# A convolution, pooling and mixture-of-experts block: the convolution norm with a bank per part, woven into the last projections, with pooled sums in halves, the zero fill moved and row counts at a tile's end

## The diff under test

- The norm's four quarters get a statistics bank each, and two root buffers in turn. The four channel groups are summed on VectorE as they come out of the convolution, so the mean is one matmul for each quarter. The orders of TensorE, ScalarE and VectorE around the last four projection units are new.
- Pooled windows of groups 2 and 3 in the second half of the sequence are summed and subtracted in halves of 512 columns, and their differences go to buffers of their own.
- The zero fill of the expert output buffer and of the row list is issued by GpSimd during the input projection, from a tile of 128 columns instead of 512.
- The output-weight pipeline and the row constants start earlier; the loads of mix tiles are issued one tile ahead, and the row constants' loads stand behind the second mix tile.
- In the mix stage a batch's row counts on TensorE, its placing on VectorE and its sending on GpSimd move to the end of a tile's work.

The diff; declarations, semaphore lists and smaller shifts of the same kind are left out.

```diff
...
@@ -53,6 +53,8 @@
 HT = SEQ // 2
+ZW = 128
+NFILL = 8
 SUB = 512
 NSUB = SEQ // SUB
 SPH = HT // SUB
@@ -60,6 +62,7 @@
 VW = NBLK + 1
 CONV_LEAD = 12
 PAIR0 = [(0, 0), (1, 0), (0, 1), (1, 1)]
+PARTS = [(2, 0), (3, 0), (2, 1), (3, 1)]
 PAIR_LAST = [(NM - 2, 0), (NM - 1, 0), (NM - 2, 1), (NM - 1, 1)]
@@ -92,13 +95,13 @@
             plan += block(m)
         last = [(half, m, s) for m, s in PAIR_LAST]
         if half:
-            plan += pooled(1, 0) + last[:2] + pooled(1, 1) + last[2:] + pooled(1, 2) + pooled(1, 3)
+            plan += pooled(1, 0) + last[:1] + pooled(1, 1) + last[1:] + pooled(1, 2) + pooled(1, 3)
         else:
             plan += pooled(0, 0) + last[:2] + pooled(0, 1) + last[2:]
     return plan
-def front_phase(nc, persist, ctx, w_ada, cols, w_in, conv_t, xT, pool_w, w_out, rows, wo_spill, row_spill, mix_spill):
+def front_phase(nc, persist, ctx, w_ada, cols, w_in, conv_t, xT, pool_w, w_out, rows, wo_spill, row_spill, mix_spill, list_dram, y_dram):
     f32, f32r = mybir.dt.float32, mybir.dt.float32r
...
@@ -148,15 +152,19 @@
     gu_col = sb("gu_col", [P, KD])
     bu_col = sb("bu_col", [P, KD])
     persist |= {"u_hi": u_hi, "u_lo": u_lo, "w_in_hi": w_hi, "w_in_lo": w_lo, "w_raw": w_raw}
+    d_part = lambda g, s: sig[:, s, :] if g == 2 else w_raw[:, 1].rearrange("p k n -> p (k n)")[:, s * SUB:(s + 1) * SUB]
+    root_of = lambda q: (root, v)[q % 2]
     wo_piece = lambda n: x_raw[:, n // 2].rearrange("p k n -> p (k n)")[:, n % 2 * PC:(n % 2 + 1) * PC]
     wo_part = lambda k: wo_piece(k % 2)
     wo_round = lambda k: wo_piece(2 + k % 2).bitcast(f32r)
-    row_of = lambda n: slots[:, 4 + n, :]
+    row_of = lambda n: slots[:, 4 + (n > 0), :]
+    b_row = slots[:, 6, :]
     ring = lambda n: slots[:, n % NRING, :]
     acc = lambda which: slots[:, NRING + which % NACC, :]
     t_buf = lambda i: slots[:, 2 * (i % 2):2 * (i % 2) + 2, :].rearrange("p a n -> p (a n)").rearrange(
         "p (j k n) -> p j k n", j=JP, k=2)
     yb_sb = lambda half, g: slots[:, (4 if half == 0 else 0) + g, :]
+    y_sum = slots[:, 6:8, :].rearrange("p a n -> p (a n)")
     mixo = lambda q: slots[:, 4 + 2 * (q % 2):6 + 2 * (q % 2), :].rearrange("p a n -> p (a n)").rearrange("p (g n) -> p g n", g=CG)
     ysq = lambda q: x_raw[:, q % 2].rearrange("p k n -> p (k n)").rearrange("p (g n) -> p g n", g=CG)
     y_of = lambda g: vT[:, g].rearrange("p j b -> p (j b)")[:, 0:SEQ]
...
@@ -291,16 +302,14 @@
         load_x(7)
         for mm in range(NM + 1, NM + 5):
             load_w(mm)
+        sp.wait_ge(yb_out[0], 16 * CG)
+        sp.dma_start(b_row, rows[ROW_BOUT:ROW_BOUT + 1, :].broadcast_to([P, D])).then_inc(b_row_in, 16)
         for g in range(CG):
             load_w(NM + 5 + 2 * g)
             for i in range(4 * g + 2, min(4 * g + 6, NT_PIECE)):
                 load_t(i)
             if g < CG - 1:
                 load_w(NM + 6 + 2 * g)
-        sp.wait_ge(b_mix_done, 1)
-        sp.wait_ge(part_taken, 6)
-        for n in range(3):
-            sp.dma_start(row_spill[n:n + 1, :], row_of(n)[0:1, :]).then_inc(row_out, 16)
     def scalar(act):
         def modulate(c):
...
@@ -359,12 +372,16 @@
             act.wait_ge(part_ps, n + 1)
             if n == 0:
                 act.wait_ge(yb_out[0], 16 * CG)
+            if n == 4:
+                act.wait_ge(row_out, 16)
             nc.scalar.activation(row_of(n // 2)[:, n % 2 * SUB:(n % 2 + 1) * SUB], mod_ps[:], ACT.Copy).then_inc(part_taken, 1)
+            if n in (3, 5):
+                act.wait_ge(part_taken, n + 1)
+                act.dma_start(row_spill[n // 2:n // 2 + 1, :], row_of(n // 2)[0:1, :]).then_inc(row_out, 16)
         def square(q):
             act.wait_ge(centered, q + 1)
             if q == 0:
-                act.wait_ge(b_mix_done, 1)
                 for n in range(2):
                     act.wait_ge(wo_out[n], 16 * KD)
             if q >= 2:
@@ -375,14 +392,17 @@
         def take_root(q):
             act.wait_ge(var_ready, q + 1)
-            if q:
-                act.wait_ge(normed, q)
-            nc.scalar.activation(root[:], stat_ps(2 * (q % 2) + 1), ACT.Sqrt, bias=eps_col[:, 0:1]).then_inc(root_ready, 1)
+            if q >= 2:
+                act.wait_ge(normed, q - 1)
+            nc.scalar.activation(root_of(q)[:], stat_ps(q), ACT.Sqrt, bias=eps_col[:, 0:1]).then_inc(root_ready, 1)
         def silu(q):
             act.wait_ge(normed, q + 1)
             if q == 0:
-                act.wait_ge(row_out, 48)
+                act.wait_ge(row_out, 32)
+                act.wait_ge(b_row_out, 16)
+            if q == 1:
+                act.wait_ge(mean_ready, NSUB)
             if q >= 2:
                 act.wait_ge(mix_out[q % 2], 32)
             for g in range(CG):
...
@@ -457,25 +477,29 @@
                 pool_in(0, 3, 1)
                 split_hi(NM + 1)
         pool_out(1, 0)
+        pool_in(1, 2, 0)
         square(0)
-        pool_in(1, 2, 0)
+        pool_out(1, 1)
         square(1)
         pool_in(1, 3, 0)
+        square(2)
         take_root(0)
+        square(3)
+        take_root(1)
+        pool_in(1, 2, 1)
         silu(0)
-        pool_out(1, 1)
-        square(2)
-        pool_in(1, 2, 1)
+        take_root(2)
+        take_root(3)
+        silu(1)
         pool_in(1, 3, 1)
-        take_root(1)
-        silu(1)
-        square(3)
         pool_out(1, 2)
-        take_root(2)
-        silu(2)
-        pool_out(1, 3)
-        take_root(3)
-        return lambda: silu(3)
+
+        def rest():
+            silu(2)
+            pool_out(1, 3)
+            silu(3)
+
+        return rest
     def vector(dve):
         chained = [0]
@@ -537,30 +561,48 @@
             dve.wait_ge(t_done, 4 * (g + 1))
             nc.vector.transpose(y_of(g).rearrange("p (b t) -> p b t", t=BL), cv_ps[:].rearrange("p j b -> p b j")).then_inc(y_done, 1)
+        def add_group(g):
+
+            dve.wait_ge(y_done, g + 1)
+            if g == 1:
+                dve.wait_ge(yb_out[0], 16 * CG)
+                dve.wait_ge(b_row_out, 16)
+            else:
+                dve.wait_ge(sum_done, g - 1)
+            before = y_of(0) if g == 1 else y_sum
+            if g < CG - 1:
+                nc.vector.tensor_tensor(out=y_sum, in0=before, in1=y_of(g), op=ALU.add).then_inc(sum_done, 1)
+            else:
+                for q in range(NSUB):
+                    at = slice(q * SUB, (q + 1) * SUB)
+                    nc.vector.tensor_tensor(out=y_sum[:, at], in0=before[:, at], in1=y_of(g)[:, at], op=ALU.add).then_inc(sum_ready, 1)
+
         def center(q):
             dve.wait_ge(mean_ready, q + 1)
             if q == 0:
                 dve.wait_ge(y_done, CG)
             for g in range(CG):
                 at = y_of(g)[:, q * SUB:(q + 1) * SUB]
-                ins = nc.vector.scalar_tensor_tensor(out=at, in0=at, scalar=bm[:, g:g + 1], in1=stat_ps(2 * (q % 2)),
+                ins = nc.vector.scalar_tensor_tensor(out=at, in0=at, scalar=bm[:, g:g + 1], in1=stat_ps(q),
                                                      op0=ALU.add, op1=ALU.subtract)
             ins.then_inc(centered, 1)
         def normalise(q):
             dve.wait_ge(root_ready, q + 1)
-            nc.vector.reciprocal(root[:], root[:]).then_inc(rstd_ready, 1)
+            nc.vector.reciprocal(root_of(q)[:], root_of(q)[:]).then_inc(rstd_ready, 1)
             dve.wait_ge(rstd_ready, q + 1)
             dve.wait_ge(squared, q + 1)
             for g in range(CG):
                 at = y_of(g)[:, q * SUB:(q + 1) * SUB]
-                ins = nc.vector.tensor_tensor(out=at, in0=at, in1=root[:], op=ALU.mult)
+                ins = nc.vector.tensor_tensor(out=at, in0=at, in1=root_of(q)[:], op=ALU.mult)
             ins.then_inc(normed, 1)
         def scale_wo(k):
             dve.wait_ge(wo_raw_in[k % 2], 16 * (k // 2 + 1))
             if k == 0:
                 dve.wait_ge(part_taken, 2)
+                dve.wait_ge(b_row_in, 16)
+                nc.vector.tensor_tensor(out=b_row, in0=b_row, in1=row_of(0), op=ALU.mult).then_inc(b_mix_done, 1)
             nc.vector.tensor_tensor(out=wo_part(k), in0=wo_part(k), in1=row_of(0), op=ALU.mult).then_inc(wo_scaled, 1)
         def lower_wo(k):
@@ -572,6 +614,12 @@
             now = pp[:, g % 2, PHALO:]
             dve.wait_ge(window_ready, half * CG + g + 1)
             nc.vector.scalar_tensor_tensor(out=now, in0=s_ab[:, g % 2, PHALO:], scalar=1.0 / WINDOWS[g], in1=now,
+                                           op0=ALU.mult, op1=ALU.subtract).then_inc(d_ready, 1)
+
+        def difference_part(g, s):
+            at = slice(PHALO + s * SUB, PHALO + (s + 1) * SUB)
+            dve.wait_ge(window_ready, CG + 2 + PARTS.index((g, s)) + 1)
+            nc.vector.scalar_tensor_tensor(out=d_part(g, s), in0=s_ab[:, g % 2, at], scalar=1.0 / WINDOWS[g], in1=pp[:, g % 2, at],
                                            op0=ALU.mult, op1=ALU.subtract).then_inc(d_ready, 1)
         nc.vector.memset(ident[:], 1.0)
...
```

(186 more changed lines are left out.)

40 lines of the change are left out of this document (20 added, 20 removed).

## What the kernel has to compute

```python
def reference(x, c, w_ada, b_ada, w_in, b_in, conv_w, conv_b, conv_ln_g, conv_ln_b,
              pool_w, pool_scale, w_out, b_out, ln1_g, ln1_b, w_router, router_bias,
              w_gate, w_up, w_down, ln2_g, ln2_b):          # x is (1, 2048, 1024)
    mod = silu(c) @ w_ada + b_ada                           # six vectors of 1024
    sh1, sc1, g1, sh2, sc2, g2 = split(mod)
    u = x * (1.0 + sc1) + sh1
    h = u @ w_in + b_in                                     # 1024 -> 1536
    a, gate, p = h[..., :512], h[..., 512:1024], h[..., 1024:]
    v = a * sigmoid(gate)
    y = depthwise_causal_conv(v, conv_w, taps=31) + conv_b
    ya = silu(layer_norm(y, conv_ln_g, conv_ln_b))          # norm over 512 channels
    # p in 4 groups of 128: mean over the last w = 2, 4, 8, 16 rows (fewer at the start)
    yb = ((window_mean(p, w) - p) @ pool_w[group]) * pool_scale
    mix = concatenate([ya, yb]) @ w_out + b_out
    x = layer_norm(ALPHA * x + (1.0 + g1) * mix, ln1_g, ln1_b)
    u2 = x * (1.0 + sc2) + sh2
    # 32 experts in 4 groups of 8: best group, its best two experts, weights normalised
    f = grouped_moe(u2, w_router, router_bias, w_gate, w_up, w_down)
    return layer_norm(ALPHA * x + (1.0 + g2) * f, ln2_g, ln2_b)
```

## Where the time went without the edit

| what | value |
|---|---|
| median time of 3 runs | 1777.69 us (1775.78 to 1779.48) |
| the profiled execution's own time | 1772.49 us |
| its span in the trace | 1770.9 us |
| mean granted clock of TensorE, share of full speed | 0.947 |
| TensorE busy | 1537.0 us (87%) |
| VectorE busy | 1074.0 us (61%) |
| ScalarE busy | 739.9 us (42%) |
| GpSimd busy | 242.3 us (14%) |
| DMA, mean over the span | 245 GB/s, 433.02 MB |
| TensorE busy from 400 to 450 us | 46.73 us, clock 0.94 |
| TensorE busy from 450 to 500 us | 14.41 us, clock 0.71 |
| TensorE busy from 600 to 750 us | 125.49 us |

### Its profile

How to read it: one execution, slowest core, us unless ns; L and a number is a source line. 1 busy time by engine, 2 the same in 40 slices (tenths; PEclk the granted TensorE clock), 3 DMA queues, 4 the chain that set the end, 5 groups by cost and what they waited for, 6 DMA issues and landing times.

```text
span 1770.9 us, 24639 instructions
## 1 busy us (share of the span) xinstructions
PE 1537.0 (87%) x7187; PEld 1240.6 (70%) x7188; DVE 1074.0 (61%) x1242; ACT 739.9 (42%) x918; POOL 242.3 (14%) x296
## 2 busy tenths in 40 slices
PE   1999799978389878837999999999999999999574
PEld 1788588865268666625888888888888888888331
DVE  6664422334457756874374555868688665577298
ACT  2331311112432111223374545867677655566243
POOL 0001400102300202221010100110101010010161
PEclk9999899989789889967999999999999999999698
DMA  7574334734679776324595567979799777796895
GB/s 276 218 277 163 131 105 170 263 142 142 213 234 343 206 269 157 107 58 163 184 344 201 203 252 279 395 292 385 303 396 402 288 286 254 271 365 223 315 310 193
DMA packets 144633, 433.02 MB, mean 245 GB/s; under 512 B 15171, under 2 KB 40003, under 8 KB 141510
## 3 DMA queue, kind: packets, MB, share of 16 engines
q1 hardware_dynamic: 104774, 319.05, 49.1%
q0 software_dynamic: 22288, 71.88, 11.8%
q10 hardware_dynamic: 17520, 41.42, 6.0%
HBM read 348.65 MB, written 83.65 MB: 244 GB/s over the span
## 4 chain that ended last, share of the span: by engine, by line
PE 74%; DVE 10%; DMA 7%; issue 6%; ACT 1%; POOL 0%; SPq 0%; ACTq 0%; DVEq 0%; POOLq 0%
PE gate_ps L1739 5%; PE gate_ps L1740 5%; PE gate_ps L1741 5%; PE y_ps L1751 5%; PE up_ps L1739 5%; PE y_ps L1752 5%; PE up_ps L1741 5%; PE y_ps L1753 5%; PE up_ps L1740 5%; PE h_ps L768 5%; PE h_ps L770 4%; PE h_ps L769 4%; DMA w_raw<-mix_spill 3%; PE xT_ps L1725 2%; PE mm_ps L1405 2%
## 5 line engine op out<-in xcount | busy, mean ns | idle before, releaser
L1677 DVE TENSOR_TENSOR wx_lo<-stage,wx_hi 128x1024 fp32r<-128x1024 f32 x384 | 443.8, 1221 | 86.3 <-ACT wx_hi L1610 86.1
L1610 ACT ACTIVATE wx_hi<-stage 128x1024 fp32r<-128x1024 f32 x384 | 374.2, 1051 | 21.5 <-ACT yo L1624 21.3
L768 PE MATMUL h_ps<-u_hi,w_in_hi 128*128 128x512 f32 x384 | 163.2, 425 | 23.1 <-DVE u_lo L516 12.1
L1739 PE MATMUL gate_ps<-wx_hi,xe_hi 128*128 128x512 f32 x376 | 149.0, 396 | 7.5 <-DVE xe_lo L1682 5.0
L1751 PE MATMUL y_ps<-wx_hi,h_hi 128*128 128x512 f32 x376 | 147.4, 392 | 8.4 <-DVE h_lo L1687 8.4
L770 PE MATMUL h_ps<-u_hi,w_in_lo 128*128 128x512 f32 x384 | 152.1, 396 | 0.0
L769 PE MATMUL h_ps<-u_lo,w_in_hi 128*128 128x512 f32 x384 | 151.7, 395 | 0.0
L1739 PE MATMUL up_ps<-wx_hi,xe_hi 128*128 128x512 f32 x376 | 150.9, 401 | 0.0
L1741 PE MATMUL gate_ps<-wx_hi,xe_lo 128*128 128x512 f32 x376 | 147.9, 393 | 0.0
L1740 PE MATMUL gate_ps<-wx_lo,xe_hi 128*128 128x512 f32 x376 | 147.8, 393 | 0.0
L1752 PE MATMUL y_ps<-wx_lo,h_hi 128*128 128x512 f32 x376 | 147.0, 391 | 0.0
(11 more groups left out here) (235 smaller groups left out, 2707.5 us busy)
## 6 DMA issues: line engine op xcount, KB each, us to landing
stage<-in_w_exp SPq DMA_DIRECT2D x384, 512.0 KB, 7.3
slots<-in_w_ada SPq DMA_DIRECT2D x48, 512.0 KB, 6.3
y_dram<-yo ACTq DMA_DIRECT2D x47, 512.0 KB, 6.7
slots<-in_conv_t SPq DMA_DIRECT2D x16, 1024.0 KB, 4.9
y_dram<-zero_i SPq DMA_DIRECT2D x8, 2048.0 KB, 12.8
w_raw<-in_w_in SPq DMA_DIRECT2D x24, 512.0 KB, 6.0
x_raw<-in_xT SPq DMA_DIRECT2D x8, 1024.0 KB, 6.6
mix_spill<-slots ACTq DMA_DIRECT2D x16, 512.0 KB, 3.2
```

Of the source, the lines that this page charges most:

```text
L768: nc.tensor.matmul(h_ps[n % NHB][:], h, u_hi[:, k, at], start=(k == 0), stop=False)
L1610: nc.scalar.activation(w_hi[:, i, :], stage[:, i, :], ACT.Copy).then_inc(hi_done[matrix], 1)
L1677: nc.vector.tensor_tensor(out=w_lo[:, i, :], in0=stage[:, i, :], in1=w_hi[:, i, :].bitcast(f32), op=ALU.subtract).then_inc(lo_done[matrix], 1)
L1739: nc.tensor.matmul(out, x_hi[:, k, :], w_hi[:, i, at], start=(k == 0), stop=False)
```

## On the chip

The kernel now needs 4.3% less time.

The changed kernel took 1702.29 us (median of 4 runs, 1700.28 to 1706.06) against 1778.59 us (4 runs, 1775.78 to 1781.2) before: a ratio of 0.9574, 95% interval 0.9551 to 0.9596, which is 76 us less. The profiled executions have spans of 1698.6 and 1770.9 us, 72.3 us apart.

The account below looks back on a forecast made before the run. TensorE, 87% busy, was taken to bound the kernel almost everywhere, but to wait where the change acts. Terms of -29, -10, -21, -9 and +8 gave -61 us: 1716 us, 8 in 10 between 1694 and 1745.

Parts of the forecast that it names:

- given back: Fill beside the projections' weight loads, three VectorE adds there, and row constants landing behind a mix load: +8 us together.
- norm and pooled sums: Last projections to first mix product: work hidden under projections, -29 us with some 15 us staying; fewer mean matmuls, -10.
- projections of the second half: No term of its own; the wait ahead of the first pooled product was counted in the norm's -29 us.
- row counts at a tile's end: Mix stage: counts behind the tile's second product hide three of four TensorE waits, -21 us; the tail's wait stays.
- mix loads without the fill beside them: Mix stage: without the zero fill, mix loads no longer hold TensorE ahead of mix products, -9 us.
- The mean term: Convolution norm: groups summed on VectorE first, so the mean saves three times 3.43 us on TensorE, -10 us.
- The other side: Projections: slow GpSimd issuing delays windows and output-weight loads, TensorE waits over 60 us more, about 1785 us; slower 0.05.

## Afterwards

### Why the prediction was right, and where its terms were off

The prediction said 1716 us, 61 us less; the kernel took 1702.3 us, 76 us less. The direction and the main cause were right. That the sum came within 15 us was partly luck: it lacked the gain in the second half's projections, took too little for the norm, and allowed too little for what would be given back, and these cancel in part.

| step | predicted, us | measured, us |
|---|---|---|
| norm and pooled sums, first pooled product of the second half to first mix product | -31 | -41.5 |
| projections of the second half | -8 | -21.0 |
| row counts at a tile's end | -21 | -19.8 |
| mix loads without the fill beside them | -9 | -11.0 |
| given back: start of the kernel | part of +8 | +13.0 |
| given back: mix stage, with the norm's gap closed | part of +8 | +11.8 |
| rest of the mix stage, experts and combination | 0 | -3.7 |
| sum | -61 | -72.2 |

The measured sum is that of the two profiled executions (72.3 us). The prediction gave 39 us for the norm, but 8.41 us of the waits in it stood ahead of the first pooled product, in the stretch of the projections; the table has them there.

**The main cause.** The largest part is the convolution norm, together with the pooled sums in halves. Before, TensorE ran out of work behind the last projections: it stood idle for 25.20 us in one piece, and 97.1 us passed from the first pooled product of the second half to the first mix product. In that piece the last pooled window was summed by 466.3 us, but its difference was formed only at 483.07 us, as it stood in VectorE's queue behind a quarter of the norm whose root came late. After, the stretch is 55.5 us. With the norm and the pooled sums alone put back, it was 95.6 us and the kernel took 1731.3 us, 29 us more than the changed one (25 us by the ratios to the kernel before). The other two parts that count, each undone alone: the load of an output-weight piece as soon as its buffer is stored (1724.8 us without it, 22 us more, 19 by the ratios), and the row counts at a tile's end (1720.7 us without it, 18 us more, 15 by the ratios). The move of the zero fill gained nothing (1699.2 us with the fill back in the mix stage, 3 us less, 8 by the ratios, and not told apart). The three parts add up to 70 of the 76 us, or 59 by the ratios; parts undone one at a time need not add up, and the rest has no experiment of its own.

**The norm's own stretch: right in cause, too small in size.** Of the 44 us of waits that it counted, 35.5 of them in this stretch, the prediction let 15 us stay, since two normalises and the last half window would still follow the last projection. About 8 us stayed, 6.4 of them ahead of the last pooled product. The last projection matmul starts at 436.80 us; the third quarter's normalise (from 432.88 us) runs mostly beside it, and only the fourth's and the half window follow. The mean term was exact: 10 us were predicted, and with four matmuls for each quarter again the stretch was 10.3 us longer and the kernel took 1711.7 us, 9 us more. Waits (28.5 us) and means make 39 of the 41.5 us; no run takes the rest apart.

**The row counts: right.** Three waits of 7.7 to 7.9 us were to go, 21 us together. Each became 1.2 us, and putting the counts back between the two products made the mix stage 19.8 us longer. The work they wait for, VectorE's choice of experts for a batch, is as long as before (5.9 us from its first to its last instruction in both traces); it now runs under the tile's second product.

**The projections of the second half: the step that was missing.** The sum had no term for the output-weight pieces. Of the 188.6 us from the projection matmul to the first pooled product, it counted only the 8.41 us wait at the end, and put it down to the norm; with the norm put back that wait stayed at 0.75 us, so this part of the term came true by luck. The stretch became 21.0 us shorter. In the kernel before VectorE waited 51.3 us for six loads of w_out, each issued only when the piece ahead of it had been lowered:

```profile
DVE x_raw L564 <- DMA x_raw<-in_w_out: 51.3, 6, 12.1
```

The two buffers gave no overlap, and other work stood behind these waits: on VectorE the transposes that free the convolution bank, and on GpSimd the first pooled window, summed only when the last piece was stored (399.11 us). With this load order alone put back VectorE waited 50.5 us again and the stretch was 187.2 us, with TensorE's waits ahead of the convolution (5.5 and 6.9 us) and none at its end. The trace before had the sign: ahead of the convolution at 359.7 us TensorE waited 6.9 us.

**What is given back: too small.** The prediction allowed 8 us for the fill beside the projections' loads, VectorE's adds, and the late row constants. Two of these cost 25 us. The start, up to the second half's matmuls, became 13.0 us longer; with the fill taken away from there it was 11.2 us shorter. And the second mix tile waited 11.0 us for the row constants. Their loads are issued when the last pooled product is done, in both kernels. Before, that was 11.5 us ahead of the first mix product, because the norm's last quarter still followed, and the last of them, issued at 491.67 us, landed in 9.8 us, beside the first tile's product. After, it is 0.8 us ahead, and the last one, issued at 455.84 us, took 13.7 us to land among the weight and mix loads: the queues moved about 400 GB/s from 443 to 470 us. ScalarE waits for these rows ahead of its rounding of the second mix tile. So the norm's 40 us are worth 29: with the norm put back, the mix stage was 11.8 us shorter. With the rounding moved ahead of ScalarE's wait for the rows, the wait was 0.6 us, 4.6 us came back at the next transposes, which need the rows, and the stage was 6.4 us shorter: a little over half was order, and the rest the late rows.

**The mix loads without the fill: right in size, but no gain in the end.** The 9 us wait at a mix load was to go, and it did; with the fill back in that stage it took 11.0 us longer. The wait then showed up at the row counts (11.3 us) and not at a product. That this comes of issuing the loads a tile ahead is likely, but no run shows it. The fill costs as much where it now stands (11.2 us).

**The other side** was to be slow issuing of finely cut fills by GpSimd. Each 2 MB fill took 1.6 to 1.9 us to issue in the projections, and GpSimd was idle for over 14 us ahead of each of the five that follow the first, so its issuing held nothing up. The cost showed in the loads beside the fill: up to the second half's matmuls ScalarE waited 88.5 us for pieces of w_in against 69.8 us with the fill taken away, and TensorE waited 7.0 us ahead of a group of the modulation's sums where it had waited 0.7 us.

**The clock.** In and behind the 11.0 us wait the chip granted TensorE half its clock, the 1.2 GHz level, and then the full 2.4 GHz again. Windows of the changed kernel (us, PE busy, PEld, DVE, ACT, POOL, PEclk, DMA share, GB/s):

```profile
462.90:473.70 10.80, 0.00 (x0) 0.00 (x0) 1.18 (x2) 4.15 (x4) 1.62 (x35) 0.70 0.85 325
473.80:477.50 3.70, 3.70 (x9) 2.93 (x10) 3.60 (x5) 0.00 (x0) 1.15 (x5) 0.52 0.86 228
477.60:487.00 9.40, 9.40 (x46) 7.67 (x45) 7.40 (x8) 1.36 (x2) 1.11 (x2) 1.00 0.64 201
```

Nine matmuls take 3.7 us behind the wait, and 46, six of them short transposes, take the 9.4 us after them. The matmuls of the product are 0.43 us apart from start to start behind the wait, and 0.23 us later. The Trainium skill, page "TensorE: Matmul & The Clock Gate", section "Part 1: The HAM clock gate (the "warmup" mystery)", describes a clock gate with these two levels, where an idle TensorE falls to the lower one, and gives 426.7 ns from start to start at 512 columns at that level. This trace agrees, with 0.43 us from one matmul of the second tile to the next at its start.

### What to carry to other kernels

Where two buffers are meant to overlap load and work, look at what releases each load: a load that waits for the neighbour's work gives no overlap, and the engine that then waits in order delays all that is behind it in its queue. Before pricing the closing of a gap, list what is issued or lands in it or right behind it, since it comes due with the next stage's first work when the gap is gone; here 12 of 40 us went that way. A transfer moved from one busy stretch to another is not saved: price it in both (here 11.0 us in one and 11.2 us in the other).

### What the runs showed of the hardware that was not expected

The fills from the 128-column tile, which the prediction took for 512-byte pieces, do not show as such. The counts of packets under 512 B and under 2 KB are those of before. Lines on DMA from the profile of the changed kernel:

```profile
DMA packets 140473, 433.02 MB, mean 255 GB/s; under 512 B 15171, under 2 KB 40003, under 8 KB 137350
...
q0 software_dynamic: 26448, 88.40, 15.4%
...
y_dram<-zero POOLq DMA_DIRECT2D x8, 2048.0 KB, 13.5
```

GpSimd's queue carries 4160 packets and 16.5 MB more than before (22288 packets and 71.88 MB then), about 4 KB for each packet, and a 2 MB fill lands in 13.5 us against 12.8 us before, each beside the other loads of its stage.
